# A layer of mixture-of-experts encoder on one core: the two fullest experts take a second set of 64 tokens on the same weights

**Trace summary.** One profiled execution on the slowest core, in us unless ns is written; L12 is line 12 of the kernel. 1 busy time (PEld: TensorE's weight loads), 2 busy tenths in 40 slices (PEclk: granted clock), 3 DMA queues, 4 the chain that ended last, 5 costly groups with the idle time before them and its releaser, 6 DMA issues.

```text
span 1357.0 us, 15632 instructions
## 1 busy us (share of the span) xinstructions
PE 1205.2 (89%) x5919; PEld 494.9 (36%) x5919; DVE 308.6 (23%) x849; ACT 180.7 (13%) x416; POOL 77.5 (6%) x146
## 2 busy tenths in 40 slices
PE   5999979989999988889888888989988898998856
PEld 4565655533333332233333232333332233333322
DVE  2333555331111111111111111111111111111153
ACT  2232432110001000000000000010000001000122
POOL 6000101000000000000000000000000000000000
PEclk9999987989999999999999999999999999999978
DMA  9560157288999999999999999999999999999941
GB/s 291 182 170 16 51 188 292 94 359 361 429 428 428 429 429 428 428 429 428 429 429 428 429 428 429 428 428 428 429 429 429 428 428 429 429 428 428 358 146 39
DMA packets 64555, 478.88 MB, mean 353 GB/s; under 512 B 9136, under 2 KB 26136, under 8 KB 38100
## 3 DMA queue, kind: packets, MB, share of 16 engines
q1 hardware_dynamic: 57968, 462.19, 82.4%
q0 software_dynamic: 4496, 16.02, 3.3%
q10 hardware_dynamic: 2068, 0.37, 0.2%
HBM read 469.32 MB, written 14.47 MB: 357 GB/s over the span
## 4 chain that ended last, share of the span: by engine, by line
DMA 57%; PE 38%; DVE 2%; ACT 1%; issue 1%; POOL 0%; SPq 0%; ACTq 0%; POOLq 0%; DVEq 0%
DMA ring<-in_w_up 55%; PE ps L752 35%; PE ps L764 1%; DMA ring<-expert_rows 1%; DMA X<-in_x_sample 0%; DMA expert_rows<-area,rowi 0%; DVE X L1438 0%; PE ps L861 0%; PE ps L863 0%; PE ps L1006 0%; PE ps L892 0%; PE ps L1088 0%; ACT H L587 0%; DVE area L1152 0%; ACT area L702 0%
## 5 line engine op out<-in xcount | busy, mean ns | idle before, releaser
L752 PE MATMUL ps<-ring,area 128*64 128x512 f32 x3232 | 728.0, 597 | 93.5 <-DMA ring<-in_w_up 77.0
L752 PEld LDWEIGHTS ps<-ring,area 128*64 128x64 f32 x3232 | 221.8, 137 | 556.4 <-issue 383.8
L1382 DVE TENSOR_SCALAR area<-ps 128x512 f32<-128x512 f32 x34 | 23.5, 692 | 429.5 <-PE ps L752 429.5
L752 PE MATMUL ps<-ring,hT 128*128 128x512 f32 (+2 forms) x320 | 109.6, 566 | 2.8 <-issue 2.3
L752 PE MATMUL ps<-H,area 128*64 128x512 f32 (+1 forms) x420 | 103.2, 609 | 2.5 <-DVE area L1356 2.5
L554 POOL DMA_INDIRECT expert_rows<-area,rowi x34 | 33.2, 977 | 979.9 <-ACT area L705 979.9
L1386 DVE TENSOR_SCALAR area<-ps 128x512 f32<-128x512 f32 x34 | 23.5, 692 | 259.7 <-PE ps L752 259.7
L752 PE MATMUL ps<-area 128*64 128x1 f32 (+6 forms) x756 | 79.0, 285 | 1.7 <-issue 1.2
L752 PE MATMUL ps<-hT,ring 128*128 128x320 f32 x256 | 74.9, 448 | 0.0
L694 ACT ACTIVATE area<-ps 128x512 f32<-128x512 f32 x35 | 20.9, 597 | 393.6 <-PE ps L752 393.6
L752 PEld LDWEIGHTS ps<-ring,hT 128*128 128x128 f32 (+1 forms) x320 | 46.4, 174 | 60.9 <-issue 57.9
(11 more groups left out here) (193 smaller groups left out, 547.8 us busy)
## 6 DMA issues: line engine op xcount, KB each, us to landing
ring<-in_w_up SPq DMA_DIRECT2D x68, 2048.0 KB, 25.8
ring<-in_w_down SPq DMA_DIRECT2D x68, 2048.0 KB, 22.6
ring<-in_w_gate SPq DMA_DIRECT2D x66, 2048.0 KB, 25.2
ring<-in_w_in SPq DMA_DIRECT2D x16, 512.0 KB, 8.6
ring<-in_w_in SPq DMA_DIRECT2D x2, 2048.0 KB, 9.5
ring<-in_w_o SPq DMA_DIRECT2D x2, 2048.0 KB, 15.6
early<-in_w_gate SPq DMA_DIRECT2D x2, 2048.0 KB, 18.9
ring<-in_w_ple_gate SPq DMA_DIRECT2D x1, 4096.0 KB, 31.6
```

The lines of the kernel that those rows point to most:

```text
L752: return T.matmul(out, lhsT, rhs, start=first, stop=last)
L1382: V.tensor_scalar(gate, ps[:, G_BANK, :], LIMIT, None, ALU.min).then_inc(g_sb, 1)
```

**Timings so far.**

| what | us |
|---|---|
| median of three runs | 1362.52 (1360.78 to 1362.62) |
| the profiled execution | 1358.81 |
| its span, first to last instruction | 1357.0 |
| TensorE busy | 1205.2 (89%) |
| VectorE busy | 308.6 (23%) |
| ScalarE busy | 180.7 (13%) |
| mean granted clock of TensorE | 0.97 |
| moved by DMA | 478.88 MB, mean 353 GB/s |

**Reference program.**

```
logits = (hf @ w_r + b_r)                       # 320 x 32
top_v, top_i = lax.top_k(logits, 4)             # 4 of 32 experts for each token
top_w = jax.nn.softmax(top_v, axis=-1)
# for each expert, for the tokens that chose it:
g = jnp.minimum(hf @ wg + bg, 7.0)              # wg, wu, wd: 1024 x 1024 each
u = jnp.clip(hf @ wu + bu, -7.0, 7.0)
y = ((u + 1.0) * (g * jax.nn.sigmoid(1.702 * g))) @ wd + bd
```

**Modification.** Two of the 32 loads serve two items each. They stand at the fixed places 6 and 18 of the order of loads (DOUBLES); the item that shares the load is called a rider. The experts at these places are found on the chip: VectorE takes the counts of tokens (one more accumulated matmul per tile of tokens gives them in a row), leaves out the first four experts (STATIC), takes the two largest, and exchanges them in the order with the experts that stood at places 6 and 18. There are now two tables, `loadtab` (the expert of each load) and `itemtab` (the expert of each item, two longer), and SP reads every expert from number 2 on from `loadtab`. Experts that the riders cover no longer ask for their item behind the 32.

A double (`double`) is the work of two items, written out beside the loops: each piece is used for the first set of 64 tokens and then for the second, and is counted as used only then. The second set has a tile of its own for its token columns (`tokT_2`), uses the bank TAB_BANK for its gate and G_BANK for its up; the tiles of gate, sigmoid, activation and output rows are shared by both. A rider runs whether or not its expert has more than 64 tokens.

The diff, cut to its core:

```
+STATIC = 4
+DOUBLES = (6, 18)
+ND = len(DOUBLES)
+BASE = NE + ND
+RIDERS = tuple(d + k + 1 for k, d in enumerate(DOUBLES))
...
@@ SP @@
+            sp.wait_ge(items_ok, 1)
+            def loaded(i):
+                return sp.value_load(loadtab[0:1, bass.ds(lin(i, 1), 1)], min_val=0, max_val=NE - 1)
-            with sp.Fori(1, NE - 2) as j:
+            with sp.Fori(1, NE - 3) as j:
+                e = loaded((j, 1))
                 for s in range(2, PPI):
                     wait_used((j, 0), s)
-                    load(lin((j, 1), 1), s)
+                    load(e, s)
+                e = loaded((j, 2))
                 for s in range(2):
                     wait_used((j, 1), s)
-                    load(lin((j, 2), 1), s)
+                    load(e, s)
...
@@ ScalarE @@
+            def double(k):
+                a, b = (None, RIDERS[k] - 1), (None, RIDERS[k])
+                token_rows(b)
+                gate_sigmoid(a)
+                gate_sigmoid(b)
+                act_columns(a)
+                token_rows(item(b, 1))
+                act_e.wait_ge(lane_ps, 3 * k + 3)
+                down_rows(a)
+                act_columns(b)
+                act_e.wait_ge(piece_used, PPI * DOUBLES[k] + 6)
+                down_rows(b)
...
@@ TensorE, tallies @@
-            counts(0)
-            counts(1)
-            positions(2, 2).then_inc(pos_ps, 1)
+            for t in range(NT):
+                pe.wait_ge(mask_ok, t + 1)
+                if t == 2:
+                    counts(0)
+                    counts(1)
+                    positions(2, 2).then_inc(pos_ps, 1)
+                last = mm(ps[:, TAB_BANK, 0:NE], ones[0:ROWS[t], :], mask[0:ROWS[t], t, :], t == 0, t == NT - 1)
+            last.then_inc(tally_ps, 1)
...
@@ TensorE @@
+            def double(k):
+                a, b = (None, RIDERS[k] - 1), (None, RIDERS[k])
+                ld = (None, DOUBLES[k])
+                pe.wait_ge(tok_ok, a[1] + 1)
+                pe.wait_ge(sel_ok, ld[1] + 1)
+                bias(0, G_BANK)
+                wait_piece(ld, 0)
+                rows_of(ring, 0, tokT, G_BANK)
+                gather(b)
+                wait_piece(ld, 1)
+                rows_of(ring, 1, tokT, G_BANK).then_inc(lane_ps, 1)
+                tokens(b)
+                bias(0, TAB_BANK)
+                bias(1, U_BANK)
+                pe.wait_ge(tok_ok, b[1] + 1)
+                product(ld, 0, tokT_2, TAB_BANK)
+                product(ld, 1, tokT_2, TAB_BANK)
+                wait_piece(ld, 2)
+                rows_of(ring, 2, tokT, U_BANK)
+                wait_piece(ld, 3)
+                rows_of(ring, 3, tokT, U_BANK).then_inc(lane_ps, 1)
+                pe.wait_ge(g_sb, a[1] + 1)
+                bias(1, G_BANK)
+                product(ld, 2, tokT_2, G_BANK)
+                product(ld, 3, tokT_2, G_BANK)
+                pe.wait_ge(y_sb, a[1])
+                bias(2, Y_BANK)
+                pe.wait_ge(act_ok, a[1] + 1)
+                columns_of(act, ACT_BANK).then_inc(actT_ps, 1)
+                gather(item(b, 1))
+                pe.wait_ge(actT_ok, a[1] + 1)
+                wait_piece(ld, 4)
+                rows_of(ring, 4, actT, Y_BANK)
+                wait_piece(ld, 5)
+                rows_of(ring, 5, actT, Y_BANK).then_inc(lane_ps, 1)
+                pe.wait_ge(act_ok, b[1] + 1)
+                columns_of(act, ACT_BANK).then_inc(actT_ps, 1)
+                pe.wait_ge(y_sb, a[1] + 1)
+                bias(2, Y_BANK)
+                tokens(item(b, 1))
+                pe.wait_ge(actT_ok, b[1] + 1)
+                product(ld, 4, actT, Y_BANK)
+                product(ld, 5, actT, Y_BANK)
...
-            with pe.Fori(1, n1) as j:
+            with pe.Fori(1, DOUBLES[0] - 1) as j:
                 trip((j, 1))
+            double(0)
+            with pe.Fori(DOUBLES[0], DOUBLES[1] - 1) as j:
+                trip((j, 2), (j, 1))
+            double(1)
+            with pe.Fori(DOUBLES[1], nl) as j:
+                trip((j, 3), (j, 1))
...
@@ VectorE @@
+            def double(k):
+                a, b = (None, RIDERS[k] - 1), (None, RIDERS[k])
+                after = item(b, 1)
+                row_table(b)
+                picks(after, expert_of(after))
+                dve.wait_ge(lane_ps, 3 * k + 1)
+                V.tensor_scalar(gate, ps[:, G_BANK, :], LIMIT, None, ALU.min).then_inc(g_sb, 1)
+                token_columns(b, tokT_2)
+                dve.wait_ge(sig_ok, a[1] + 1)
+                V.tensor_tensor(gate, gate, sig, ALU.mult)
+                dve.wait_ge(lane_ps, 3 * k + 2)
+                act_rows(a, U_BANK)
+                row_numbers(a)
+                dve.wait_ge(act_ok, a[1] + 1)
+                dve.wait_ge(piece_used, PPI * DOUBLES[k] + 2)
+                gate_rows(b, TAB_BANK)
+                dve.wait_ge(piece_used, PPI * DOUBLES[k] + 4)
+                dve.wait_ge(actT_ps, a[1] + 1)
+                act_rows(b, G_BANK)
+                row_table(after)
+                picks(item(after, 1), expert_of(item(after, 1)))
+                token_columns(after)
+                selected(expert_of(after))
+                row_numbers(b)
...
@@ VectorE, choice of the two experts, between selected(0) and need_ok @@
+            dve.wait_ge(tally_ps, 1)
+            V.tensor_copy(order, iota_e)
+            link(V.scalar_tensor_tensor(score, ps[:, TAB_BANK, 0:NE], float(NE), iota_e, ALU.mult, ALU.add))
+            link(V.scalar_tensor_tensor(score, iota_e, float(STATIC), score, ALU.is_ge, ALU.mult))
+            link(V.max(out=two, in_=score))
+            link(V.max_index(out=two_i[:, :], in_max=two, in_values=score))
...
+            def exchange(place, e):
+                V.tensor_scalar(swap, iota_e, float(place), None, ALU.is_equal)
+                V.tensor_scalar(there, order, e, None, ALU.is_equal)
+                V.tensor_scalar(moved[:, 0:1], order[:, place:place + 1], -1.0, e, ALU.mult, ALU.add)
+                link(V.tensor_scalar(moved[:, 1:2], order[:, place:place + 1], e, None, ALU.subtract))
+                link(V.scalar_tensor_tensor(here, swap, moved[:, 0:1], order, ALU.mult, ALU.add))
+                link(V.scalar_tensor_tensor(order, there, moved[:, 1:2], here, ALU.mult, ALU.add))
```

More of the change, by code:

```diff
@@ L170, in build @@
         tabf = cut(COLS)
+        tokT_2 = cut(GW).rearrange("p (c n s) -> p c n s", c=QC, n=2)
+        score, order, swap = cut(NE), cut(NE), cut(NE)
+        here, there = cut(NE), cut(NE)
+        two = cut(8)
+        moved = cut(4)
+        row_of = cut(1)
+        covered = cut(1)
+        loadf = cut(COLS)
         assert a <= 9216
@@ L1017, in bias, with rows_of @@
                     mm(down(ps[:, b, :], n), sel, bparts[:, r, n * GW:(n + 1) * GW], True, False)
[L1019 to L1025, removed]
+            def rows_of(w, s, stat, b):
+                w = w[:, s, :].rearrange("p (c n) -> p c n", c=QC)
                 for c in range(QC):
@@ L1028, in product, with wait_piece, trip @@
                         last = mm(down(ps[:, b, :], n), stat[:, c, s % 2, :], w[:, c, n * GW:(n + 1) * GW], False, s % 2 == 1 and c == QC - 1)
-                last.then_inc(piece_used, 1)
-            def trip(i):
+                return last
+            def wait_piece(ld, s):
+                if ld[0] is None and ld[1] == 1 and s < 2:
+                    pe.wait_ge(ahead[s], 16)
+                else:
+                    pe.wait_ge(wst[s], lin(ld, 16, 16 if ld[0] is None and ld[1] == 0 or s >= 2 else 0))
+            def product(ld, s, stat, b):
+                wait_piece(ld, s)
+                rows_of(early if ld[0] is None and ld[1] == 1 and s < 2 else ring, s, stat, b).then_inc(piece_used, 1)
+            def trip(i, ld=None):
+                ld = ld or i
                 pe.wait_ge(tok_ok, lin(i, 1, 1))
-                pe.wait_ge(sel_ok, lin(i, 1, 1))
+                pe.wait_ge(sel_ok, lin(ld, 1, 1))
                 bias(0, G_BANK)
-                product(i, 0, tokT, G_BANK)
+                product(ld, 0, tokT, G_BANK)
                 if i is FIRST:
                     tables()
-                product(i, 1, tokT, G_BANK)
+                product(ld, 1, tokT, G_BANK)
                 bias(1, U_BANK)
-                product(i, 2, tokT, U_BANK)
-                product(i, 3, tokT, U_BANK)
+                product(ld, 2, tokT, U_BANK)
+                product(ld, 3, tokT, U_BANK)
                 if i is not FIRST:
@@ new lines, in _ @@
+            dve.wait_ge(tally_ps, 1)
[4 more added lines that the diff above has]
+            link(V.max_index(out=two_i[:, :], in_max=two, in_values=score))
+            link(V.tensor_copy(two, two_i[:, :]))
+            link(V.tensor_scalar(covered, row_of, two[:, 0:1], None, ALU.is_equal))
@@ L1407, in _ @@
             dve.wait_ge(table_ps, 1)
-            link(V.tensor_copy(tabf[0:1, NE:NE + EXTRA], ps[0:1, TAB_BANK, 128:128 + EXTRA]))
-            link(V.memset(tabf[0:1, NE + EXTRA:COLS], 0.0))
```

(28 more changed lines are left out.)

79 lines of the change are left out of this document (53 added, 26 removed).

**Effect.** Faster: a run takes 2.8% less time than it did.

The changed kernel took 1323.06 us (median of four, 1321.77 to 1323.57); the kernel before 1361.65 beside it. The ratio is 0.9718 (95% interval 0.9701 to 0.9734), 38.6 us less. Forecast were 1321 and a ratio of 0.969.

A forecast was written before the change was run, and what follows sets the result against it. Weight transfers bound the expert loop; two saved loads (58.7 us) less 8.5 us of DMA idle per double save 41.6 us, small edits 0, giving 1321 us from a median of 1362.5; own range 1314 to 1333, full range 1312 to 1336.

The forecast's parts named there:

- What bounds, and the loads saved: Expert loop: weight transfers set the pace at 429 GB/s; two loads fewer, 29.3 us each, remove 58.7 us.
- The hole: In each double the DMA stream stops until slot 4 is free at 48.95 us: 8.5 us lost.
- The layout of TensorE's order: Inside a double: slots 4 and 5 released at 48.95 and 52.4 us, next trip at 52.6 us.
- The wait for the second set's columns: Inside a double: TensorE waits for VectorE's limit of the gate and columns until 12.0 us, 0.7 us of stall.
- Catching up: Behind each double: TensorE has 14.4 us to make up at 3.6 us a trip, four trips.
- The restart: At the stop: 7.8 us from issue to landing by the trace row; the skill page's 6.8 us would shorten it 1 us.
- The small edits: Tallies, choice, exchanges, tables and table reads: taken as 0, bounds -0.5 and +3 us; choice done at about 279 us.
- the sum: Whole kernel: profiled 1358.8 us less 41.6 is 1317.2; profile 3.7 us under the median, so 1320.9 us, ratio 0.969.
- Order of the rivals: Whole kernel: ring absorbs all, 1304, 4%; no catching up or milder stall, 12%; uncovered riders, 2%; new program stretches, 2%.
- The slower rival of uncovered riders: Doubles: chosen experts miss the extra items, 34 experts still loaded, each double costs 8.5 us: 1380 us, 2%.
- The stall of new program stretches: Changes between loops and straight stretches: fetching over 10.4 us at each of four cancels the gain; at 15 us 1381; 2%.

The follow-up runs named there:

- The run with the choice alone: Changed kernel without doubles or riders, keeping the choice of experts, exchange, tables and table reads, 34 loads: 1362.44 us, ratio 1.0003 to the kernel before.
- the later session: Second double moved from load 18 to 29, run again: 1325.48 us, ratio 0.9724 to the kernel before, beside the unaltered changed kernel at 1322.01 us.
- when provoked: Changed kernel with covered experts still asking for their own item, so both doubles on top of 34 loads: 1381.55 us, ratio 1.0136 to the kernel before.

**Why the prediction was right, step by step.**

- **What bounds, and the loads saved.** 64 issues of each kind in place of 68, 453.83 MB in place of 478.88. In the loop, from the end of the first wait for piece 3 to that of the last: 1263.21 - 428.40 = 834.8 us before, 1224.51 - 430.46 = 794.1 after. That is 40.8 us; 41.6 were forecast. The row of before that the earlier trace rows doesn't have:

```profile
428.40 3.68 PE ps L752 x16
```

  That the loop's sum came out so near is in part luck. The forecast priced a saved load at 29.3 us, by its bytes, where the stream's own step is 29.81; and each hole at 8.5 us, where 9.4 and 9.2 were measured. 59.6 - 18.6 = 41.0 fits the 40.8; the two terms were off by 0.9 and 1.6 us in all, against each other.
- **The hole.** Forecast 8.5 us each, measured 9.4 and 9.2. The layout of TensorE's order held to 0.5 us (slot 4 issued to at 49.7 us in, forecast 49.3; next trip at 53.1, forecast 52.6). The stream ran dry sooner, at about 41.3 us in and not 42.5 (606 GB/s x us moved from 486 us on are 1.4 us of full rate). These are 0.4 and 1.2 us more, less 0.7 us worth of other traffic in the stop (296 GB/s x us from 488 to 496 us). Why it was dry sooner was not followed up. The wait for the second set's columns was 0.23 us and not 0.7: it ended at 11.9 us in (forecast 12.0), but TensorE came to it at 11.7 and not 11.3.
- **Catching up.** Four trips, as forecast: they begin at 499.23, 525.34, 551.45 and 577.56 us, three of 26.11 us, and in the fourth TensorE waits for a transfer again (1.05 us, at 589.29). Behind the second double it is the fourth too (0.97 us, at 956.40). The run with one trip between the doubles shows the same account from the other side.
- **The restart.** The Trainium skill's fit (DMA: Bandwidth & Descriptors, Anatomy of one DMA), made for the other queue path, would have made the hole 1 us smaller. 2.5 us worth of full rate was moved in the 4.2 us from the issue to 500 us, so 1.7 us were lost behind it, as in the earlier trace rows, and the hole came out larger than forecast, not smaller.
- **The small edits.** All hidden: the choice was ready at 279.9 us, TensorE asked at 283.2. The run with the choice alone agrees.
- **What I got too large.** Of the 41.6 us only 38.6 came in the medians; 0.8 of the 3.0 are missing in the loop. In the two profiles the rest lies outside it: the changed kernel passed the point behind the attention 1.9 us later (225.4 against 223.5), and the tail was 1.7 us longer. Neither can be put down to the change: the first differs by as much between executions of one kernel, and most of the second (1.4 us) is one piece of matmuls whose time goes with the granted clock. A second profile of the kernel before passed the point behind the attention at 226.2:

> The kernel before, once more with a profile. The changed kernels' profiles reach the copy behind the attention (first of its kind) at 225.4 to 226.7 us, the one profile of the kernel before at 223.5. If this is the spread of single executions (the clock's lower level lasts for other lengths at 28 to 44 us), it will be anywhere from 223.5 to 227; if it belongs to the change, 223.5.

  It took 1361.56 us. It and the other eleven profiles lie at 225.4 to 228.8, so the one on which the sum rested, 3.7 us under its kernel's median, was an early one. In the tail the changed kernel's matmul piece at 1269 us took 10.13 us, in the first profile of the kernel before, at 1307 us, 8.76: the granted clock stayed at the lower level for longer (0.50 over the first 4 us and then 0.82 over 6, against 0.52 and 1.00). Over all profiles this piece takes 8.5 to 10.2 us, 9.5 in the run with the choice alone and 9.1 in the changed kernel's second profile. In the later session the medians were 1362.21 and 1322.01, 40.2 us apart, so 1.6 of the 2.2 us missing outside the loop lie between two sessions.
- **Order of the rivals.** The slower rival of uncovered riders had 1380; measured, when provoked, 1381.6. The stall of new program stretches did not show on TensorE: its one gap in a double is the 0.23 us.

**What to carry to other kernels.**

Where a ring of buffers feeds the engine, work that uses one load twice holds the ring, so its price is not the engine's extra time but the stretch for which the stream finds no free slot: lay out releases against arrivals. That price holds for an engine that begins the step level with the stream; a lag that it still carries is added (10.4 us here), so such doubled steps belong far apart. And a buffer that only the start uses can take the pieces that find no place: two idle slots gave back another 1.3%.

**What was not expected of the hardware.**

The last scatter of 64 rows took 2.7 to 3.0 us with the DMA engines to itself and 5.7 to 6.1 us beside a weight stream, so a tail that starts later can cost less than the delay. And single executions differ by several us ahead of the experts, by TensorE's clock: the same 262 matmuls from about 27 us on took 55.0 us where the mean granted clock from 28 to 44 us was 0.89 (five profiles), 56.5 to 56.6 at 0.79 (five, both of the kernel before among them) and 58.2 at 0.68 (three). The two profiles of the kernel before, alike up to there, then take 139.6 and 142.8 us to the point behind the attention, with 0.89 and 0.87 from 100 to 222 us. The 262 matmuls are the same work in all of them; what set the clock apart the runs do not show.
